# Gain by a matmul, tile-wise start of the projections, and forget products after the first column group

## What was changed

The gain row is loaded once and spread over 128 partitions by two matmuls of a row of ones into two PSUM banks; VectorE multiplies the frame tiles by it from there. Meta tokens are loaded after the frames. The eight warm-up matmuls go. The turned half tiles go to other banks, the low parts are made in another order, and the first column group waits for each half tile by itself. The meta turn stands after the first step of the first column group, the forget products after the whole of it. The work on the forget gates (sum with the bias, Exp, Ln, running sum) moves to the second column group.

```diff
     xin = sb("xin", [P, NT, D], 27)
-    gain_mix = sb("gain_mix", [P, D], 43)
+    gain_row = sb("gain_row", [1, D], 43)
+    ones_row = sb("ones_row", [1, P], 47)
     meta_in = sb("meta_in", [META, D], 116)
...
     FIRST = P
+    LO_ORDER = tuple(2 * i for i in range(NT)) + tuple(2 * i + 1 for i in range(NT))
+    GAIN_BANKS = (3, 7)
+    META_BANK = 4
+
+    def turn_bank(n):
+
+        return n // 2 + NT * (n % 2)
...
-            sp.dma_start(meta_in[:, :], meta_tokens).then_inc(ld_x[NT], 16)
+            sp.dma_start(gain_row[:, :], norm_mix_g).then_inc(ld_first, 16)
             sp.dma_start(xin[:, 0, :], frames[0]).then_inc(ld_x[0], 16)
             sp.dma_start(cst[:, 0:FIRST], consts[:, 0:FIRST]).then_inc(ld_const, 16)
-            sp.dma_start(gain_mix[:, :], norm_mix_g.to_broadcast([P, D])).then_inc(ld_first, 16)
             for i in range(1, NT):
                 sp.dma_start(xin[:, i, :], frames[i]).then_inc(ld_x[i], 16)
+            sp.dma_start(meta_in[:, :], meta_tokens).then_inc(ld_x[NT], 16)
...
         def _(pool):
+            pool.memset(ones_row[:, :], 1.0)
             for part in (wf_hi, wf_lo):
                 last = pool.memset(part[:, :, :].bitcast(F32), 0.0)
             last.then_inc(zeroed, 1)
...
-            squares(meta_in[:, :], ss[0:META, NT:NT + 1], ld_x[NT], True)
             squares(xin[:, 0, :], ss[:, 0:1], ld_x[0], True)
             squares(xin[:, 1, :], ss[:, 1:2], ld_x[1], False)
             act.wait_ge(var_ok, 2)
             estimate(rstd[:, 0:2], nw1[:, 0:2])
             for i in range(2, NT):
-                squares(xin[:, i, :], ss[:, i:i + 1], ld_x[i], i < NT - 1)
+                squares(xin[:, i, :], ss[:, i:i + 1], ld_x[i], True)
+            squares(meta_in[:, :], ss[0:META, NT:NT + 1], ld_x[NT], False)
             act.wait_ge(var_ok, 3)
             estimate(rstd[:, 2:], nw1[:, 2:])
 
-            for n in range(2 * NT):
+            def turned_hi(n):
                 i, half = n // 2, n % 2
                 act.wait_ge(tp_done, n + 1)
                 act.activation(hnT[0][:, 4 * half:4 * half + 4, META + P * i:META + P * (i + 1)],
-                               ps[n][:, :].rearrange("p (k t) -> p k t", k=4), ACT.Copy).then_inc(hi_ok, 1)
-                if n == 5:
-                    act.wait_ge(ld_wf, 16)
-                    act.wait_ge(zeroed, 1)
-                    act.activation(wf_hi[:, :, 0:HEADS], wf[:, :, :], ACT.Copy).then_inc(wf_h, 1)
-            act.wait_ge(tp_done, 2 * NT + 1)
-            act.activation(hnT[0][:, :, 0:META], ps[0][:, 0:KD * META].rearrange("p (k t) -> p k t", k=KD),
-                           ACT.Copy).then_inc(hi_ok, 1)
+                               ps[turn_bank(n)][:, :].rearrange("p (k t) -> p k t", k=4), ACT.Copy).then_inc(hi_ok, 1)
+
+            def meta_hi():
+                act.wait_ge(tp_done, 2 * NT + 1)
+                act.activation(hnT[0][:, :, 0:META], ps[META_BANK][:, 0:KD * META].rearrange("p (k t) -> p k t", k=KD),
+                               ACT.Copy).then_inc(hi_ok, 1)
+
+            def forget_hi():
+                act.wait_ge(ld_wf, 16)
+                act.wait_ge(zeroed, 1)
+                act.activation(wf_hi[:, :, 0:HEADS], wf[:, :, :], ACT.Copy).then_inc(wf_h, 1)
 
             def move_hi(n, src):
...
+            for n in range(5):
+                turned_hi(n)
             for c in range(4):
                 act.wait_ge(ld_b[c], 16)
                 for kp in range(4):
                     move_hi(4 * c + kp, land_b[c][:, 2 * kp:2 * kp + 2, :])
                     if kp == 0 and c > 0:
                         evacuate(c - 1)
-                if c == 0:
-
+                    if kp == 0 and c == 0:
+                        for n in range(5, 2 * NT):
+                            turned_hi(n)
+                    if kp == 1 and c == 0:
+                        meta_hi()
+                        forget_hi()
+                if c == 1:
                     act.wait_ge(fx_ok, 1)
                     link(act.activation(fa[:, :], fa[:, :], ACT.Exp))
                     act.activation(fa[:, :], fa[:, :], ACT.Ln, bias=1.0).then_inc(fe_ok, 1)
-                if c == 1:
                     act.wait_ge(meta_done, 1)
...
                 dve.wait_ge(ld_x[i], 16)
-                tt(xs[:, i, :], xin[:, i, :], gain_mix[:, :], ALU.mult)
-
-            dve.wait_ge(ld_first, 16)
-            by_gain(0)
-            by_gain(1)
-            for g, cols in enumerate((slice(0, 2), slice(2, NT + 1))):
+                for half, b in enumerate(GAIN_BANKS):
+                    cols = slice(512 * half, 512 * (half + 1))
+                    last = tt(xs[:, i, cols], xin[:, i, cols], ps[b][:, :], ALU.mult)
+                last.then_inc(gained, 1)
+
+            def factors(g, cols):
                 dve.wait_ge(sq_sum, g + 1)
                 ts(nw1[:, cols], ss[:, cols], 1.0 / D, EPS, ALU.mult, ALU.add).then_inc(var_ok, 1)
                 dve.wait_ge(rs_est, g + 1)
                 refine(rstd[:, cols], nw1[:, cols], nw3[:, cols])
-                if g == 0:
-                    dve.wait_ge(ld_const, 16)
-                for i in (0, 1) if g == 0 else (2, 3, NT):
-                    ts(by_rstd[:, i, :], ident, rstd[:, i:i + 1], None, ALU.mult).then_inc(hn_ok, 1)
-                if g == 0:
-                    by_gain(2)
-                    by_gain(3)
-            tt(meta_x[:, :], meta_in[:, :], gain_mix[0:META, :], ALU.mult).then_inc(gained, 1)
-            for n in range(2 * NT):
+
+            def diagonal(i):
+                ts(by_rstd[:, i, :], ident, rstd[:, i:i + 1], None, ALU.mult).then_inc(hn_ok, 1)
+
+            def turned_lo(n):
                 i, half = n // 2, n % 2
                 at = (slice(None), slice(4 * half, 4 * half + 4), slice(META + P * i, META + P * (i + 1)))
                 dve.wait_ge(hi_ok, n + 1)
-                tt(hnT[1][at], ps[n][:, :].rearrange("p (k t) -> p k t", k=4), hnT[0][at].bitcast(F32),
+                tt(hnT[1][at], ps[turn_bank(n)][:, :].rearrange("p (k t) -> p k t", k=4), hnT[0][at].bitcast(F32),
                    ALU.subtract).then_inc(lo_ok, 1)
-                if n == 5:
-                    dve.wait_ge(wf_h, 1)
-                    tt(wf_lo[:, :, 0:HEADS], wf[:, :, :], wf_hi[:, :, 0:HEADS].bitcast(F32), ALU.subtract).then_inc(wf_l, 1)
-            dve.wait_ge(hi_ok, 2 * NT + 1)
-            mps = ps[0][:, 0:KD * META].rearrange("p (k t) -> p k t", k=KD)
-            tt(hnT[1][:, :, 0:META], mps, hnT[0][:, :, 0:META].bitcast(F32), ALU.subtract)
-            dve.tensor_copy(metaT[:, :, :], mps).then_inc(lo_ok, 1)
+
+            def meta_lo():
+                dve.wait_ge(hi_ok, 2 * NT + 1)
+                mps = ps[META_BANK][:, 0:KD * META].rearrange("p (k t) -> p k t", k=KD)
+                tt(hnT[1][:, :, 0:META], mps, hnT[0][:, :, 0:META].bitcast(F32), ALU.subtract)
+                dve.tensor_copy(metaT[:, :, :], mps).then_inc(lo_ok, 1)
+
+            def forget_lo():
+                dve.wait_ge(wf_h, 1)
+                tt(wf_lo[:, :, 0:HEADS], wf[:, :, :], wf_hi[:, :, 0:HEADS].bitcast(F32), ALU.subtract).then_inc(wf_l, 1)
+
+            factors(0, slice(0, 2))
+            dve.wait_ge(ld_const, 16)
+            dve.wait_ge(gain_ok, 1)
+            for i in range(2):
+                diagonal(i)
+                by_gain(i)
+            by_gain(2)
+            factors(1, slice(2, NT + 1))
+            for i in range(2, NT + 1):
+                diagonal(i)
+            dve.wait_ge(ld_x[NT], 16)
+            for half, b in enumerate(GAIN_BANKS):
+                cols = slice(512 * half, 512 * (half + 1))
+                tt(meta_x[:, cols], meta_in[:, cols], ps[b][0:META, :], ALU.mult)
+            by_gain(3)
+            for n in LO_ORDER[0:3]:
+                turned_lo(n)
 
             def move_lo(n, src):
...
                     move_lo(4 * c + kp, land_b[c][:, 2 * kp:2 * kp + 2, :])
+                    if kp == 0 and c == 0:
+                        for n in LO_ORDER[3:]:
+                            turned_lo(n)
+                    if kp == 1 and c == 0:
+                        meta_lo()
+                        forget_lo()
                     if kp == 0 and c > 0:
                         evacuate(c - 1)
-                    if kp == 1 and c == 0:
+                    if kp == 0 and c == 1:
 
                         dve.wait_ge(f_done, 1)
...
                         link(ts(fx[:, :], fx[:, :], 0.0, None, ALU.min))
-                if c == 0:
+                if c == 1:
...
                     tt(w_rt[:, :, :], w_rt[:, :, :], bc(gain_r[:, :].unsqueeze(2), [P, KD, RT]), ALU.mult)
-                if c == 1:
-
                     dve.wait_ge(sq_sum, 3)
                     dve.reduce_sum(ssh[0:META, 1, NT, :], sqm[:, :].rearrange("p (h d) -> p h d", h=HEADS), axis=AX.X)
                     dve.reduce_sum(ssh[:, 1, 0:NT, :].rearrange("p i h -> p (i h)"), by_head, axis=AX.X).then_inc(var_ok, 1)
...
-            for _ in range(8):
```

(68 more changed lines are left out.)

## What the kernel has to compute

```python
hn = rmsnorm(h, norm_mix_g)                  # h: 16 meta rows + 512 frames, 1024 wide
proj = hn @ w_in                             # q, k, v, forget (8 columns), pool, gates
log_f = log_sigmoid(proj[..., F_OFF:P_OFF] + b_forget)
fcum = cumsum(log_f, axis=1)                 # used by the attention
...
# rmsnorm: x * rsqrt(mean(x * x, axis=-1) + eps) * g
```

## Where the time went without the edit

| what | before |
|---|---|
| median of 3 runs (lowest, highest) | 662.49 us (660.96, 662.58) |
| the profiled execution: its time, its span | 662.02 us, 660.2 us |
| TensorE busy in the span | 604.2 us (92%) |
| VectorE, ScalarE busy | 284.7 us, 191.6 us |
| TensorE busy in 30 to 50 us, in 75 to 170 us | 20.0 us, 95.0 us |
| granted TensorE clock in 12 to 17 us, in 17 to 22 us | 0.66, 1.00 |
| moved by DMA in 0:8, 8:12, 12:17 us | 205, 280, 266 GB/s |
| VectorE: gain of one 128x1024 tile from SBUF | 2.44 us for two |
| VectorE: subtraction of 128x512 with one operand in PSUM | 3.66 us for six |
| VectorE: gain of the 16x1024 meta tile | 1.21 us |
| TensorE: meta turn; meta products | 1.95 us; 7.05 us |

### Profiler output for the unedited kernel

One profiled execution on the slowest core, in us unless ns is written; L12 is line 12 of the kernel. 1 busy time (PEld: TensorE's weight loads), 2 busy tenths in 40 slices (PEclk: granted clock), 3 DMA queues, 4 the chain that ended last, 5 costly groups with the idle time before them and its releaser, 6 DMA issues.

```text
span 660.2 us, 9628 instructions
## 1 busy us (share of the span) xinstructions
PE 604.2 (92%) x3498; PEld 415.6 (63%) x3498; DVE 284.7 (43%) x634; ACT 191.6 (29%) x349; POOL 82.7 (13%) x136
## 2 busy tenths in 40 slices
PE   4999999999999999989999979899899888787885
PEld 3985888876767677778888855555455444443442
DVE  4642433366665666767752355222222221122125
ACT  4441532404444434464444231111111111100110
POOL 1000000000000000000000002333333322222200
PEclk8999999999999999999999989999999988988898
DMA  6793630011422255212279975999999999999956
GB/s 236 220 244 103 233 155 0 0 44 36 83 63 96 64 96 185 69 35 93 89 304 410 390 272 205 376 407 406 407 407 408 406 407 408 407 409 405 393 208 252
DMA packets 63742, 155.68 MB, mean 236 GB/s; under 512 B 12884, under 2 KB 25812, under 8 KB 63712
## 3 DMA queue, kind: packets, MB, share of 16 engines
q1 hardware_dynamic: 58176, 144.98, 60.3%
q0 software_dynamic: 4960, 8.23, 3.4%
q10 hardware_dynamic: 576, 2.10, 0.8%
HBM read 147.04 MB, written 16.27 MB: 247 GB/s over the span
## 4 chain that ended last, share of the span: by engine, by line
PE 59%; DMA 18%; SPq 13%; DVE 3%; issue 3%; ACT 2%; POOL 1%; DVEq 0%; POOLq 0%; ACTq 0%
PE ps L1415 35%; DMA w<-in_w 11%; SPq L506 7%; DMA xg<-hn_rows,ixg 4%; PE ps L1755 4%; PE ps L1785 3%; DMA land_b<-in_w_in 3%; SPq L454 3%; PE ps L1593 3%; PE ps L1521 2%; PE ps L1537 2%; SPq L509 1%; PE ps L1738 1%; PE ps L1476 1%; PE ps L1648 1%
## 5 line engine op out<-in xcount | busy, mean ns | idle before, releaser
L1755 PE MATMUL ps<-w,xT 128*64 128x256 f32 x1024 | 125.2, 395 | 23.1 <-DMA w<-in_w 21.4
L1755 PEld LDWEIGHTS ps<-w,xT 128*64 128x64 f32 x1024 | 76.3, 142 | 77.9 <-issue 36.7
L943 ACT ACTIVATE ye<-ps 128x512 f32<-128x512 f32 x30 | 17.9, 597 | 158.6 <-PE ps L1785 158.6
L1785 PE MATMUL ps<-w2s,hhT 128*64 128x512 f32 x240 | 58.8, 611 | 0.0
L1329 DVE SCALAR_TENSOR_TENSOR hh<-ps,gcol,ex 128x128 f32<-128x128 f32 x32 | 11.2, 351 | 104.4 <-ACT ex L934 104.4
L628 POOL DMA_INDIRECT y_rows<-ye,ixs x30 | 30.8, 1028 | 24.8 <-POOL ixs L625 24.8
L1332 DVE COPY hhT<-ps 128x128 f32<-128x128 f32 x32 | 9.3, 292 | 55.8 <-PE ps L1775 54.7
L615 POOL DMA_INDIRECT xg<-hn_rows,ixg x29 | 30.4, 1047 | 22.9 <-POOL ixg L612 22.9
L1314 DVE TENSOR_TENSOR xT<-ps,gain_x 128x512 f32<-128x512 f32 x32 | 22.1, 692 | 17.4 <-PE ps L1738 17.3
L790 ACT ACTIVATE probs<-sc,nmx 128x144 f32<-128x144 f32 (+3 forms) x32 | 18.1, 568 | 36.0 <-DVE nmx L1106 36.0
L1785 PEld LDWEIGHTS ps<-w2s,hhT 128*64 128x64 f32 x240 | 14.8, 138 | 21.8 <-issue 18.8
(11 more groups left out here) (299 smaller groups left out, 1155.1 us busy)
## 6 DMA issues: line engine op xcount, KB each, us to landing
w<-in_w SPq DMA_DIRECT2D x128, 512.0 KB, 15.2
w2s<-in_w SPq DMA_DIRECT2D x32, 1024.0 KB, 18.2
land_b<-in_w_in SPq DMA_DIRECT2D x4, 2048.0 KB, 17.6
land_s<-in_w_in SPq DMA_DIRECT2D x8, 1024.0 KB, 10.2
y_rows<-zero_rows SPq DMA_DIRECT2D x8, 512.0 KB, 6.7
land_e<-in_w_out SPq DMA_DIRECT2D x2, 2048.0 KB, 8.2
yfin<-y_rows SPq DMA_DIRECT2D x8, 512.0 KB, 6.7
nfb<-nf_rows SPq DMA_DIRECT2D x4, 528.0 KB, 4.2
```

Source lines behind the costliest of these rows:

```text
L943: act.activation(ye[s % ROWS][:, :], ps[6 + b][:, :], ACT.Copy).then_inc(y_ev, 1)
L1755: last = mm(ps[2 + b][CAP * fh:CAP * (fh + 1), 0:2 * P].rearrange("p (w f) -> p w f", w=2), held, w13[s][:, :, h, k:k + P], start=c == 0 a ...
L1785: last = mm(ps[6 + b][CAP * dh:CAP * (dh + 1), :], hhT[b][:, CAP * j:CAP * (j + 1)], w2s[s][:, j, 512 * dh:512 * (dh + 1)], start=j == 0, ...
```

## Expected

The prediction took the first 110 us, with TensorE busy almost without a gap, to set all that follows. 662.5 - 0.1 (front) + 2.2 (stall), and a little for half-clock turns, gave 664.8 us, range 662.4 to 667.4.

## Timing with the edit

The kernel now needs 0.55% more time.

| what | before | after |
|---|---|---|
| median (lowest, highest) | 662.99 us (660.96, 666.41), 20 runs | 666.07 us (663.9, 671.4), 20 runs |
| ratio, 95% interval | 1 | 1.0055 (1.0038 to 1.0071): 3.6 us slower (2.5 to 4.7) |
| span of the profiled execution | 660.2 us | 662.1 us |
| TensorE busy | 604.2 us | 608.3 us |
| first product of the first column group | 30.85 us | 23.21 us |

A forecast was written before the change was run, and what follows sets the result against it.

The forecast's parts named there:

- Room of 1.8 us, 3.9 to 4.1 put in, a stall of 2.2 us: Third group's weight split: ready at 81.40, wanted at about 83.2; Exp and Ln move ahead of it; TensorE stalls about 2.2 us.
- The sum: Whole kernel: 662.5 - 0.1 + 2.2 us, and a little for a half-clock start of the turns, gives 664.8 us.
- whatever moves the front moves all that follows: First 110 us, TensorE busy almost without a gap: moving that work moves all behind it, as it releases the expert loads.
- The front wins nothing: Start to end of forget products: first product near 23.4 us, forget products end near 53.6, no gain within a microsecond.
- VectorE paces that start: From the second frame tile's landing at 8.9 us, VectorE's steps take about 14.5 us, so the first product starts near 23.4.
- The weight load comes at 52: Load the meta products wait for: with the 0.5 MB broadcast gone from the queue, it lands near 52 us instead of 53.53.
- A half-clock start of the turns: TensorE's turns at the start: a little time, not given a number, added to the sum for starting at half clock.
- The way to the other side: Second tile lands earlier, VectorE's steps overlap, the weight load's 1.6 us is gained, reductions wait less: 662.0 us, not slower.

The follow-up runs named there:

- changed, second profile: The changed kernel run again with no edit, against the kernel before: 665.99 us median, ratio 1.0056 (1.0028 to 1.0083).

## Looking back

### Why the prediction was right on the whole, and which steps missed

**Main cause.** The change makes the kernel 3.6 us slower (2.5 to 4.7) because the Exp and Ln of the forget gates, 3.9 us of ScalarE with their two table loads, were moved to the end of the second column group. There they stand ahead of the squares, these ahead of VectorE's reductions, and these ahead of the split of the weights for the third group. That split ended at 85.6 us instead of 81.4, and TensorE waited 2.6 us for it. With Exp, Ln and the running sum put 16.6 us earlier in the changed kernel, and nothing else changed, the ratio to the kernel before was 0.9999 (0.9975 to 1.0024); with them late in the kernel before, and nothing else, it was 1.0079 (1.0049 to 1.0109). The three were always moved together; that nearly all of the delay is Exp and Ln is read from the trace.

**Room of 1.8 us, 3.9 to 4.1 put in, a stall of 2.2 us.** This was the forecast for the third group. It was right in mechanism, a little small in size: the split moved by 4.17 us, the 3.9 of Exp and Ln and 0.27 more that ScalarE waited for the running sum, and the room was 1.6 us (ready at 81.40, taken at 82.96), as the third group begins before the last product of the second one is out of TensorE. The stall was 2.6 us. The third group's first step then ended 2.8 us later than before, and the first row turn of the experts came 3.1 us later; the 0.3 to 0.4 between are a longer wait for the ranks of the routing (1.1 against 0.7 us).

**The sum.** The forecast came to 2.3 us over the old median, against 3.6 measured; the mis-sized term is this stall. It was also forecast that whatever moves the front moves all that follows. In the two profiles 1.2 of the 3.1 us came back in the expert stage, where TensorE waited 2.7 us less for expert weights (18.7 against 21.4 us), so the spans differ by 1.9 us; the medians of 20 runs differ by 3.1.

**The front wins nothing.** Right in its outcome: the first product was forecast at 23.4 and came at 23.21, the end of the forget products at 53.6 and came at 53.57. The products start 1.7 us before the old start of TensorE's product work (24.95), and the meta turn of 1.9 us, which used to be done ahead of it, now lies behind it.

**VectorE paces that start.** This step missed, and the forecast of 23.4 was met with some luck. The second frame tile was there at 8.16 us, where 8.9 was forecast and 10.47 measured before; the way from there to the first product took 15.05 us, where 14.5 was forecast from a list of VectorE's work (its terms add up to 14.3). What came last in the changed kernel was the load of the first column group's weights, at 20.82:

```profile
20.84 1.06 ACT L752 ACTIVATE mov0hi<-land_b 128x1024 fp32r<-128x1024 f32 x1 [1.15 <-DMA land_b<-in_w_in]
21.93 1.23 DVE L1057 TENSOR_TENSOR mov0lo<-land_b,mov0hi 128x1024 fp32r<-128x1024 f32 x1 [0.80 <-ACT mov0hi L752]
```

ScalarE stood still 1.15 us for it and VectorE 0.80 us for ScalarE. With the forget products behind the meta products the same wait was 1.20 us and the first product came at 24.16. In the two other profiles with the new front ScalarE did not wait for this load; the first product came at 22.76 and 23.65, 14.6 and 14.4 us behind the second tile. In the last of them the chain of waits runs over TensorE's turns from 13.56 to 20.68 us and two steps of ScalarE before it comes to VectorE's first split of the weights. In neither chain does VectorE's list of work set the pace.

**The weight load comes at 52.** This step missed. It reasoned that the queue moves about 0.3 MB a microsecond, so 0.5 MB less in front bring everything behind forward. The loads that the meta products wait for, the weights of the last two column groups, were issued from 31.88 us on (before: 31.73), behind thirteen smaller loads that were not changed. In a kernel with the forget products put behind the meta products, where TensorE was ready for these at 48.7 us, they still started at 53.99. These are rows of SyncE's timeline in the changed kernel, 0 to 60 us (start, duration of the issue):

```profile
4.51 1.35 SPq L442 DMA_DIRECT2D land_b<-in_w_in  x1
5.91 7.10 SPq L444 DMA_DIRECT2D land_b<-in_w_in  x1
13.05 4.69 SPq L462 DMA_DIRECT2D cst<-in_consts  x1
...
22.41 1.52 SPq L462 DMA_DIRECT2D w_rt<-in_w_group  x1
23.97 5.57 SPq L462 DMA_DIRECT2D w_rt<-in_w_router  x1
...
31.88 2.30 SPq L465 DMA_DIRECT2D land_b<-in_w_in  x2
```

The load of the router weights, 128 KB in rows of 128 bytes, was issued from 23.97 to 29.54 us; in the kernel before it was from 25.99 to 29.39:

```profile
25.99 3.40 SPq L454 DMA_DIRECT2D w_rt<-in_w_router  x1
```

So the lead of 2.0 us with which the change came there was lost in that one issue. The Trainium skill, "DMA: Bandwidth & Descriptors", section "Why small descriptors are slow (HBM only)", gives each packet and each descriptor a fixed cost beside its bytes. No run here shows whether that is what held the issue: the same load with the same rows held SyncE 3.40 us in one execution and 6.70 us in another, and no run takes the small loads apart. What does show is that the landing follows the issue. The second of the two loads landed 19.9 to 20.3 us after its own issue began in all six profiles: at 53.5 us before and in the changed kernel, 53.9 (forget products behind), 54.0 (the kernel before with Exp and Ln late), 55.0 (changed, second profile) and 53.0 (Exp and Ln early). A sooner start of the products could therefore win nothing, as the meta products wait for these loads.

**A half-clock start of the turns.** The forecast added a little for TensorE turning the frame tiles at a low clock, as in 12 to 17 us of the kernel before, where the granted clock was 0.66. This term did not come: it was 1.00 there in the changed kernel. It was 1.00 as well in the kernel before with Exp and Ln late, whose front is the old one with its warm-up matmuls, so the 0.66 was not a fixed mark of that front either.

**The way to the other side.** The forecast named as the strongest way to no loss that the second tile lands earlier, the gain of the weight load is taken in full and the stall shrinks (662.0 us). The tile did land earlier, by 0.7 us against the forecast, but the load gained nothing and the stall was 2.6 us and not smaller than 2.2.

**What stays open.** The measured ratio is about 1 us above the wait of 2.6 us (the lower end of its interval is at it), and the late Exp and Ln alone cost 5.2 us (3.2 to 7.2) with the same wait of 2.6 us in the trace. The runs of one kernel scatter by 5 to 8 us, and in that scatter the longer ones tend to carry the lower granted clock: of the 20 runs of the changed kernel one of 663.95 us has a mean of 0.974 over the whole kernel and the one of 671.4 us has 0.962. The mean over those 20 is 0.970, over ten with Exp and Ln late alone 0.970, and 0.972 over 23 of the kernel before. Whether the moved work has a part in that difference, or it is chance, is not shown.

### What to carry to other kernels

An engine off the critical path has room only between two deadlines. Before moving its work, read the place where it lands: when the next product of that engine is wanted, when it is ready now, and what the moved work costs with its table loads; here 1.6 us of room met 4.2, of which Exp and Ln were 3.9. When a front is sped up, look for the load that ends it and see whether its issue moves at all: here 0.5 MB taken out ahead of it left its issue at 31.88 us (31.73 before), and it landed at the same 53.5. Work on forget gates or the like, which nobody wants soon, belongs in the longest stretch in which the engine stands idle (here ScalarE from 48.9 to 66.5 us of the changed kernel).

### What the runs showed of the hardware that was not expected

In two of four profiles with the new front, the granted clock fell to the lower of its two levels (1.2 of 2.4 GHz) in the middle of dense matmuls. This is the changed kernel with Exp and Ln early, in steps of 2 us (window: length, busy us of TensorE, its weight loads, VectorE, ScalarE and GpSimd with counts, then the granted clock, the DMA share and GB/s):

```profile
30.00:32.00 2.00, 2.00 (x16) 1.88 (x16) 0.27 (x2) 0.58 (x3) 0.00 (x0) 1.00 0.42 59
32.00:34.00 2.00, 2.00 (x7) 1.54 (x6) 1.53 (x4) 0.79 (x1) 0.00 (x0) 0.57 0.81 40
34.00:36.00 2.00, 2.00 (x6) 1.54 (x6) 0.05 (x1) 0.00 (x0) 0.00 (x0) 0.58 0.99 233
36.00:38.00 2.00, 2.00 (x10) 1.64 (x9) 0.00 (x0) 0.00 (x0) 0.00 (x0) 1.00 1.02 255
```

TensorE was busy throughout; its last wait before had been 0.30 us, ending at 23.65. The first profile of the changed kernel had idled 1.48 us up to 23.21 and kept the full clock. Over 30 to 36 us the mean was 0.72 in this kernel and in the second profile of the changed one (0.50 in 32 to 34 us), and 1.00 in the first profile of it, in that with the forget products behind, in the kernel before and in that with late Exp and Ln. A stretch of 6 us at 0.72 gives 1.7 us less work, and these two profiles have their meta products at 55.64 and 55.09 us, not 53.64. In the first of the two the weights had landed at 53.0, so the delay is TensorE's own; in the second they landed at 54.96, and the load would have held the products anyway. What triggers it was not tried. The kernel with Exp and Ln early equals the kernel before within its interval, so if nothing offsets it, it costs at most 1.6 us on average (the upper end, 1.0024).

A table load took 1.28 us, and the activation behind it began 0.01 us after its end (74.35 to 74.36 in the chain). The Trainium skill, "ScalarE: Activation LUTs", section "What ACT_TABLE_LOAD costs", states 1283 ns for the load, which agrees, and a drain of about 1380 ns with it. No such time shows around the loads here; the measurement decides, and the two switches cost 2.6 us together.
